# Inputs of the two-segment stream loaded during the linear attention, its last stores issued by SP, the window attention's tables loaded early

## The chip, the cores and the metric

The kernel runs on the 8 NeuronCores of one Trainium2 chip. Every core runs the same program on its own 128 latent tokens and their neighbourhood; the cores exchange nothing. The metric is the device time of the slowest core, in microseconds (us). A core has a matrix engine (TensorE, PE in the profile, its weight loads PEld), three engines for elementwise work (VectorE or DVE, ScalarE or ACT, GpSimd or POOL), a queue engine that mostly issues transfers (SyncE or SP), and 16 DMA engines.

## The reference, cut to what matters

Two layers of a diffusion backbone over 1024 latent tokens and 256 context tokens, width 1024. Layer 0 mixes by neighbourhood attention (8 heads) beside a gated linear attention that runs in both directions, layer 1 by grouped window attention with sinks and rotary positions.

```python
for i in range(DEPTH):
    hl, hc = modulate(rmsnorm(xl, ...), ...), modulate(rmsnorm(xc, ...), ...)
    if i % 2 == 0:
        yc, yl = mixer_na_gla(hc, hl, ...)      # concatenation of both mixers' heads
    else:
        yc, yl = mixer_swa(hc, hl, ..., cos, sin, need_ctx)
    xl = xl + m_l[2] * rmsnorm(yl @ w_out[i], g_mix_post[i])
    hl = modulate(rmsnorm(xl, g_ffn_pre[i]), m_l[3], m_l[4])
    xl = xl + m_l[5] * rmsnorm(conv_ffn(hl, w_up[i], conv_w[i], conv_b[i], w_down[i]), g_ffn_post[i])
    if need_ctx:                                # layer 0 alone: the same for the context
        xc = ...
return xl
```

## The kernel before

The program is a row of stages: `proj` (layer 0's input projection), `na` (neighbourhood attention), `gla` (linear attention), `body` (the two-segment stream), `swa` (window attention), `out1`, `up1`, `down1`. Each stage is one block: at its end every engine drains and all five meet at a barrier, so no instruction of a stage starts before all engines have left the one before. Stages hand their activations on through scratch tensors in HBM (`y0_d`, here the mixers' output, `proj1_d`, the projection for `swa`).

`gla_stage` walks 6 tiles of 128 tokens in each direction (`order`); backward, the 2 context tiles come first, then the 4 window tiles. Per tile PE also forms one product with a modulation tile of `w_mod` (1.5 MB each, 2 buffers), which ACT requests two products ahead (L164). `y_ev` counts the gated output tiles in `gla_sr`; SP stores them to `y0_d` in two pieces and waits for both to land (`stored`, up to L2202). The decays `la` are read for the last time by the backward scan (`scan(1)`, counted by `scanned`), which DVE does at the forward walk's first tile.

`body_stage` is one stream of steps over two segments of columns, near (388 latent tokens) and context (256): output projection (16 steps: 8 for the context, then 8 near), then the up, down and next input projections. Every step multiplies one 128x1024 block of weights. Precision is kept by three products of float32r halves, so each block passes three places: SP loads it into `raw` (3 slots, L2805), ACT rounds it (`split`, `w_hi`, L2921), DVE takes the rest (`low`, `w_lo`, L3016), then PE does 24 matmuls (L2899). The inputs `y` are cut in the same way by ACT (`y_high`), DVE and POOL (`y_low`). ACT and DVE run in program order: ahead of the loop over steps ACT does `split(0)`, eight `y_high` of the context, `split(1)`, eight `y_high` of the near segment; in step t it does `split(t + 2)` and then copies step t's result out of PSUM. `mod_derive` on DVE finishes the modulation vectors, and ACT waits for it ahead of the loop. Window attention's input comes from the last 16 jobs ("in", "query"), whose results POOL stores (L3205); at the end POOL waits for all of them.

`attention_stage` with `banded` is `swa`: SP issues the rotary tables, the 10 loads of head group 0 (queries, queries with swapped pairs, keys and swapped keys twice, values), mask and sinks, 10 loads of group 1, then 8 blocks of `w_o1`. DVE rotates group 0 when all its 10 loads have landed, POOL rotates the later groups.

The functions that the diff touches:

## Time and profile before

| | |
|---|---|
| median of 3 runs | 1611.5 us (1611.25 to 1612.37) |
| profiled execution, its own time | 1606.02 us |
| its span on the slowest core (core 6) | 1603.9 us (all cores 1599.0 to 1603.9) |
| PE busy | 1375.3 us, 86% |
| DVE, ACT, POOL busy | 796.0, 627.6, 292.5 us |
| `body`'s first transfer issued, first matmul | 679.39 us, 687.64 us |
| `swa`'s first transfer issued, first rotation | 1338.41 us, 1349.36 us |
| mean granted TensorE clock | 0.93 of full |

The profile is one execution, seen on its slowest core; its own time is the span and 2.1 us around it. Times inside the trace are from the span's start. A busy share is an average over stages with different limits, so the places above are read from the timeline, where each row gives start, length, engine, line, operation and in brackets how long the engine had been idle and what ended that. "SPq" and "ACTq" are transfers being issued.

### The profile page before, as it was taken

How to read it: one execution, taken by the hardware profiler on the slowest of the kernel's cores; microseconds unless marked ns; L12 is line 12 of the kernel's file. 1: busy time of each engine (PE TensorE's matmuls, PEld its weight loads, DVE VectorE, ACT ScalarE, POOL GpSimd, SP SyncE). 2: the span in 40 equal slices, each digit the busy share in tenths (PEclk: the TensorE clock that was granted, in tenths of full speed). 3: DMA queues.
4: the chain of work that ended last, by engine and by line, in shares of the span. 5: the costliest groups of instructions: out<-in, count | busy, mean ns of one | idle time of the engine just before them, and what ended most of it. 6: DMA issues, size and time to landing. Idle time of an engine off the chain costs nothing. (4 is left out here: it accounts for less than half of the span.)

```text
span 1603.9 us, 25259 instructions; the slowest of 8 cores (1599.0 to 1603.9 us)
## 1 busy us (share of the span) xinstructions
PE 1375.3 (86%) x9964; PEld 1234.0 (77%) x9964; DVE 796.0 (50%) x1520; ACT 627.6 (39%) x1157; POOL 292.5 (18%) x342
## 2 busy tenths in 40 slices
PE   3899999978997488669789999999998984977968
PEld 1799888866663265469789999999998883767967
DVE  1576632225542856646764454565337553734421
ACT  1574421235552542254553333344444432523310
POOL 0221100121100203112320111112324042401100
PEclk9899999989996699879899999999999997988989
DMA  9897633569825547383342222234545455336984
GB/s 270 260 294 223 187 103 97 160 199 284 259 90 156 200 160 235 119 261 134 120 133 83 90 76 89 80 128 141 167 139 132 156 183 163 112 102 193 312 267 139
DMA packets 118038, 268.45 MB, mean 167 GB/s; under 512 B 11904, under 2 KB 64544, under 8 KB 117792
## 3 DMA queue, kind: packets, MB, share of 16 engines
q1 hardware_dynamic: 89584, 214.67, 43.5%
q10 hardware_dynamic: 21840, 33.03, 6.3%
q0 software_dynamic: 6496, 19.14, 3.3%
q8 instruction: 80, 1.31, 0.3%
q14 instruction: 38, 0.31, 0.1%
HBM read 242.08 MB, written 24.72 MB: 166 GB/s over the span
## 5 line engine op out<-in xcount | busy, mean ns | idle before, releaser
L2899 PE MATMUL body_ps<-body_region,body_w_hi 128*128 128x388 f32 (+1 forms) x2496 | 534.2, 316 | 35.8 <-DVE body_w_lo L3016 18.3
L2899 PEld LDWEIGHTS body_ps<-body_region,body_w_hi 128*128 128x128 f32 x2496 | 413.5, 193 | 40.1 <-DVE body_w_lo L3016 23.3
L2899 PE MATMUL body_ps<-body_region,body_w_lo 128*128 128x388 f32 (+1 forms) x1248 | 357.1, 315 | 0.0
L1579 PE MATMUL proj_ps<-proj_area,proj_w_hi 128*128 128x512 f32 (+2 forms) x1040 | 254.1, 344 | 3.8 <-POOL proj_area L1744 3.4
L2899 PEld LDWEIGHTS body_ps<-body_region,body_w_lo 128*128 128x128 f32 x1248 | 224.6, 193 | 0.0
L3016 DVE TENSOR_TENSOR body_w_lo<-body_w_raw,body_w_hi 128x1024 fp32r<-128x1024 f32 (+1 forms) x132 | 160.2, 1215 | 82.1 <-ACT body_w_hi L2921 82.1
L1579 PEld LDWEIGHTS proj_ps<-proj_area,proj_w_hi 128*128 128x128 f32 x1040 | 182.7, 191 | 23.3 <-issue 3.7
L1579 PE MATMUL proj_ps<-proj_area,proj_w_lo 128*128 128x512 f32 (+2 forms) x520 | 167.6, 342 | 0.0
L2921 ACT ACTIVATE body_w_hi<-body_w_raw 128x1024 fp32r<-128x1024 f32 (+1 forms) x132 | 135.6, 1029 | 75.5 <-PE body_ps L2899 48.8
L3126 DVE SCALAR_TENSOR_TENSOR body_wide<-body_ps,pcol,body_wide 128x255 f32<-128x255 f32 (+1 forms) x176 | 89.3, 547 | 138.9 <-ACT body_wide L2996 137.7
L2996 ACT ACTIVATE body_wide<-body_ps,pcol 128x388 f32<-128x388 f32 (+1 forms) x88 | 51.3, 615 | 154.0 <-PE body_ps L2899 154.0
L1655 DVE TENSOR_TENSOR proj_w_lo<-proj_w_raw,proj_w_hi 128x1024 fp32r<-128x1024 f32 x57 | 69.5, 1222 | 75.8 <-ACT proj_w_hi L1595 75.7
L1579 PEld LDWEIGHTS proj_ps<-proj_area,proj_w_lo 128*128 128x128 f32 x520 | 99.3, 191 | 9.5
L1595 ACT ACTIVATE proj_w_hi<-proj_w_raw 128x1024 fp32r<-128x1024 f32 x57 | 60.1, 1055 | 85.7 <-PE proj_ps L1579 61.5
L782 PE MATMUL up_ps<-region,ring 128*128 128x130 f32 x704 | 81.4, 279 | 1.2 <-DVE region L591 1.2
L782 PEld LDWEIGHTS up_ps<-region,ring 128*128 128x128 f32 x704 | 81.2, 194 | 1.3 <-issue 1.3
L2054 DVE CUSTOM_DVE_ANT_0 na_ps_s<-na_ps_s,na_bias 128x896 f32<-128x896 f32 (+1 forms) x48 | 40.9, 893 | 47.9 <-PE na_ps_s L1925 47.9
L1616 ACT ACTIVATE proj_out<-proj_ps 128x256 f32<-128x256 f32 (+3 forms) x41 | 20.1, 491 | 88.6 <-PE proj_ps L1579 83.6
L782 PE MATMUL down_ps<-region,ring 128*128 128x128 f32 x352 | 42.0, 285 | 13.9 <-DMA region<-scratch_hid 13.9
L782 PEld LDWEIGHTS down_ps<-region,ring 128*128 128x128 f32 x352 | 41.8, 201 | 14.1 <-issue 14.1
L640 DVE SCALAR_TENSOR_TENSOR up_conv<-up_ps,pcol,up_conv 128x128 f32<-128x128 f32 x88 | 30.9, 351 | 39.0 <-ACT up_conv L525 37.3
L3196 POOL DMA_DIRECT2D scratch_hid<-body_wide x22 | 12.3, 560 | 206.2 <-DVE body_wide L3137 206.2
(338 smaller groups left out, 1916.6 us busy)
## 6 DMA issues: line engine op xcount, KB each, us to landing
body_w_raw<-in_w_up SPq DMA_DIRECT2D x60, 512.0 KB, 3.6
ring<-in_w_up SPq DMA_DIRECT2D x44, 512.0 KB, 5.7
gla_w_mod<-in_w_mod ACTq DMA_DIRECT2D x14, 1536.0 KB, 7.1
proj_w_raw<-in_w_a SPq DMA_DIRECT2D x41, 512.0 KB, 5.7
body_w_raw<-in_w_dn SPq DMA_DIRECT2D x32, 512.0 KB, 3.9
ring<-in_w_dn SPq DMA_DIRECT2D x16, 704.0 KB, 6.4
na_w_mod<-in_w_mod ACTq DMA_DIRECT2D x7, 1536.0 KB, 10.1
na_bias<-in_na_bias SPq DMA_DIRECT2D x8, 1280.0 KB, 14.5
```

What stands on the lines that cost most here:

```text
L640: dve.scalar_tensor_tensor(cv[b % 4][:, to], src(ps[b % SLOTS]), tap_of(b, tap), cv[b % 4][:, to], ALU.mult, ALU.add)\
L782: m = pe.matmul(at(b, s, lo - lo % 2, hi - lo), w[:, k * P:(k + 1) * P], h[:, K, a:a + hi - lo], start=(K == 0 and n == 0), stop=(K == kt ...
L1579: m = pe.matmul(ps[t % 3][:, at:at + n], wt[t % CUT_W][:, K * P:(K + 1) * P], h, start=(K == 0 and i == 0), stop=(K == KD - 1 and i == 2))
L1595: act.activation(w_hi[t % CUT_W][:], raw[t % RAW_W][:], ACT.Copy).then_inc(whi, 1)
L1616: return act.activation(o, i, ACT.Copy, scale=scale)
L1655: dve.tensor_tensor(w_lo[t % CUT_W][:], raw[t % RAW_W][:], w_hi[t % CUT_W][:].bitcast(F32), ALU.subtract).then_inc(wlo, 1)
L2054: dve.tensor_tensor_reduce(s, s, bias[r][:, u % 2, tile(p) % WIN_TILES, 0:n], -1.0, 3.0e38, ALU.add, ALU.min, mx[:, u % 2:u % 2 + 1]).then ...
L2899: m = pe.matmul(at(j, s), wt[n % CUTS][:, w], h[s][:, K, :], start=(opens(t, K) and i == 0), stop=(shuts(t, K) and i == 2))
L2921: act.activation(w_hi[n % CUTS][:, 0:k], raw[slot(t)][:, 0:k], ACT.Copy).then_inc(whi, 1)
L2996: m = act.activation(cv[u % 4][:, SEG[s][0]:SEG[s][1]], at(j, s), ACT.Identity, scale=tap_of(b, 1), bias=tap_of(b, 3))
L3016: dve.tensor_tensor(w_lo[n % CUTS][:, 0:k], raw[slot(t)][:, 0:k], w_hi[n % CUTS][:, 0:k].bitcast(F32), ALU.subtract).then_inc(wlo, 1)
L3126: dve.scalar_tensor_tensor(to, at(j, s, tap // 2, hi - lo - 1), tap_of(b, tap), to, ALU.mult, ALU.add).then_inc(tapped, 1)
```

## The change

It has four parts. (1) Three blocks of `body`'s weights and the context half of `y` get their own memory, which lies over `la` (`body_raw`, `body_y`); SP loads them inside `gla`, after `scanned`: the weights and the first half of `y` (neighbourhood heads) at once, the second half after the context's gated tiles are stored. (2) The last two stores of `gla` count on `y_stored`, which SP waits for inside `body`, between the two loads of the near `y`; `gla` ends without waiting for them. (3) In `body`, DVE cuts weights and context inputs before `mod_derive`, and the near `y_high` and `y_low` are done one by one in steps 0 to 7; POOL clears semaphores after its first `y_low`. (4) `swa`'s tables have memory of their own and are loaded by SP at the end of `body`; the last 4 results of `body` are stored by SP, the 12 before by POOL as hitherto; in `swa`, 4 of group 0's 10 loads are issued by ACT.

```diff
@@ gla_stage, SP
-                cut = WIN_TILES // 2
-                sp.wait_ge(y_ev, NT - cut)
-                sp.dma_start(out[:, :, cut * P:QTOK], sr[:, :, cut * P:QTOK]).then_inc(stored, 16)
-                sp.wait_ge(y_ev, NT)
-                sp.dma_start(out[:, :, 0:cut * P], sr[:, :, 0:cut * P]).then_inc(stored, 16)
-                sp.wait_ge(stored, 32)
+                sp.wait_ge(scanned, 2 * PAIRS)
+                for n in range(RAWS):
+                    sp.dma_start(net.body_raw[n][:], net.w_o0[n]).then_inc(net.body_w_in[n], 16)
+                y_ctx = net.y0_d[:, WIN:QTOK].rearrange("(k p) t -> p k t", p=P)
+                half = KD // 2
+                sp.dma_start(net.body_y[:, 0:half, :], y_ctx[:, 0:half, :]).then_inc(net.body_y_in[0], 16)
+                sp.wait_ge(y_ev, CTX_TILES)
+                sp.dma_start(out[:, :, WIN:QTOK], sr[:, :, WIN:QTOK]).then_inc(stored, 16)
+                sp.wait_ge(stored, 16)
+                sp.dma_start(net.body_y[:, half:KD, :], y_ctx[:, half:KD, :]).then_inc(net.body_y_in[1], 16)
+                for n in range(2):
+                    sp.wait_ge(y_ev, CTX_TILES + (n + 1) * WIN_TILES // 2)
+                    tiles = slice((1 - n) * WIN // 2, (2 - n) * WIN // 2)
+                    sp.dma_start(out[:, :, tiles], sr[:, :, tiles]).then_inc(net.y_stored, 16)
@@ body_stage, SP
-                load_weights(0)
                 load_y(0)
+                sp.wait_ge(net.y_stored, 32)
                 load_y(1)
-                load_weights(1)
-                load_y(2)
-                load_y(3)
-                load_weights(2)
-                load_y(4)
-                load_y(5)
...
+                sp.wait_ge(mm, first_of("in", 0))
+                for dst, src in ((net.rope_q, net.rope_q_d), (net.rope_k, net.rope_k_d), (net.swa_mask, net.swa_mask_d)):
+                    sp.dma_start(dst[:], src.rearrange("n p t -> p n t")).then_inc(net.swa_const_in, 16)
+                sp.dma_start(net.swa_sinks[:], net.swa_sink[0:1, :].to_broadcast([P, SWA_HEADS])).then_inc(net.swa_const_in, 16)
+                for n in range(LAST, len(plains)):
+                    store(sp, n).then_inc(last_stored, 16)
+                sp.wait_ge(last_stored, 16 * 4)
@@ body_stage, ACT
                 split(1)
-                for k in range(KD):
-                    y_high(0, k)
                 act.wait_ge(mod_derived, 2 + len(layer_0) + len(layer_1))
                 for t in range(S):
...
                     split(t + 2)
+                    if t < KD:
+                        y_high(0, t)
@@ body_stage, DVE
-                done = mod_derive(net, dve, 0, MOD_TILES * len(MOD_FIRST), 6 * KD, layer_0, mod_derived, 0)
-                mod_derive(net, dve, 1, 0, 6 * KD, layer_1, mod_derived, done)
                 low(0)
                 for k in range(0, KD, 2):
                     y_low(1, k)
                 low(1)
-                for k in range(0, KD, 2):
-                    y_low(0, k)
+                done = mod_derive(net, dve, 0, MOD_TILES * len(MOD_FIRST), 6 * KD, layer_0, mod_derived, 0)
+                mod_derive(net, dve, 1, 0, 6 * KD, layer_1, mod_derived, done)
@@ body_stage, POOL (LAST = len(plains) - 4)
-                        pool.dma_start(net.proj1_d[b * P:(b + 1) * P, first:first + w], plain[n % 4][:, 0:w]).then_inc(stored[n % 4], 16)
+                        if n < LAST:
+                            store(pool, n).then_inc(stored[n % 4], 16)
@@ attention_stage, banded: SP, then ACT ahead of its first work
-                    for dst, src in ((rope_q[:], net.rope_q_d), (rope_k[:], net.rope_k_d)):
-                        sp.dma_start(dst, src.rearrange("n p t -> p n t")).then_inc(const_in, 16)
-                    load(0)
-                    sp.dma_start(mask[:], net.swa_mask_d.rearrange("n p t -> p n t")).then_inc(mask_in, 16)
-                    sp.dma_start(sink_all[:], net.swa_sink[0:1, :].to_broadcast([P, SWA_HEADS])).then_inc(mask_in, 16)
+                    load_queries(sp, 0)
+                    load_keys(sp, 0, 0)
                     load(1)
...
+                else:
+                    load_keys(act, 0, 1)
+                    load_values(act, 0)
```

How the queues stand now. SP from the last load of the linear attention (`gla_sr`) to the first steps of `body`, before:

```order
L2195 DMA gla_sr<-scratch_proja 128x4x768
L2199 DMA scratch_y<-gla_sr 128x4x512
L2201 DMA scratch_y<-gla_sr 128x4x256
L2180 UNCONDITIONAL_BRANCH
L2800 UNCONDITIONAL_BRANCH
L2805 DMA body_w_raw<-in_w_o 128x1024
L2810 DMA body_whole<-scratch_y 128x2x256 x2
L2805 DMA body_w_raw<-in_w_o 128x1024
L2810 DMA body_whole<-scratch_y 128x2x256 x2
L2805 DMA body_w_raw<-in_w_o 128x1024
L2814 DMA body_wide<-scratch_y 128x4x388 x2
L2805 DMA body_w_raw<-in_w_o 128x1024 x2
```

And of the change:

```order
L2203 DMA gla_sr<-scratch_proja 128x4x768
L2207 DMA body_raw<-in_w_o 128x1024 x3
L2210 DMA body_y<-scratch_y 128x4x256
L2212 DMA scratch_y<-gla_sr 128x4x256
L2214 DMA body_y<-scratch_y 128x4x256
L2218 DMA scratch_y<-gla_sr 128x4x256 x2
L2188 UNCONDITIONAL_BRANCH
L2825 UNCONDITIONAL_BRANCH
L2834 DMA body_wide<-scratch_y 128x4x388 x2
L2830 DMA body_raw<-in_w_o 128x1024 x2
```

The branches are the block's end and the next one's start: three weight blocks and the context inputs moved ahead of them. ACT at the start of `body`, before:

```order
L2921 ACTIVATE body_w_hi<-body_w_raw 128x1024
L2928 ACTIVATE body_region<-body_whole 128x256 x8
L2921 ACTIVATE body_w_hi<-body_w_raw 128x1024
L2928 ACTIVATE body_region<-body_wide 128x388 x8
L2921 ACTIVATE body_w_hi<-body_w_raw 128x1024
L2989 ACTIVATE body_whole<-body_ps,gate 128x256
```

And of the change:

```order
L2942 ACTIVATE body_w_hi<-body_raw 128x1024
L2946 ACTIVATE body_region<-body_y 128x256 x8
L2942 ACTIVATE body_w_hi<-body_raw 128x1024 x2
L2946 ACTIVATE body_region<-body_wide 128x388
L3007 ACTIVATE body_whole<-body_ps,gate 128x256
L3008 ACTIVATE body_sq<-body_ps 128x256
```

The third block's rounding no longer stands behind the eight roundings of the near inputs. SP from the end of `body` into `swa` (`in_w_c` are `body`'s last weights), before:

```order
L2805 DMA body_w_raw<-in_w_c 128x1024 x16
L2799 UNCONDITIONAL_BRANCH
L960 UNCONDITIONAL_BRANCH
L1018 DMA swa_rope_q<-in_rope_q_d 128x2x130
L1018 DMA swa_rope_k<-in_rope_k_d 128x2x644
L978 DMA swa_q<-scratch_proj 128x2x130
L981 DMA swa_q_sw<-scratch_proj 64x2x130 x2
L985 DMA swa_k<-scratch_proj 64x644
L987 DMA swa_k_sw<-scratch_proj 32x644 x2
L985 DMA swa_k<-scratch_proj 64x644
L987 DMA swa_k_sw<-scratch_proj 32x644 x2
L988 DMA swa_vt<-scratch_proj 64x644
```

And of the change:

```order
L2830 DMA body_raw<-in_w_c 128x1024 x16
L2857 DMA rope_q<-in_rope_q_d 128x2x130
L2857 DMA rope_k<-in_rope_k_d 128x2x644
L2857 DMA swa_mask<-in_swa_mask_d 128x2x642
L2858 DMA swa_sinks<-in_swa_sink 128x16
L2822 DMA scratch_proj<-body_wide 128x256 x4
L2824 UNCONDITIONAL_BRANCH
L980 UNCONDITIONAL_BRANCH
L963 DMA swa_q<-scratch_proj 128x2x130
L966 DMA swa_q_sw<-scratch_proj 64x2x130 x2
L972 DMA swa_k<-scratch_proj 64x644
L974 DMA swa_k_sw<-scratch_proj 32x644 x2
```

The tables moved ahead of the block's end, four stores came to SP, and group 0 has 6 issues on SP, followed by group 1's.

## Rows read from the trace of the kernel before

**Rows 1.** Windows of 5 us: length, busy of PE, PEld, DVE, ACT, POOL, clock, DMA share, GB/s.

```profile
685.00:690.00 5.00, 2.19 (x8) 1.93 (x9) 1.99 (x3) 2.35 (x5) 1.54 (x2) 0.50 0.96 286
...
700.00:705.00 5.00, 2.28 (x10) 2.28 (x11) 4.69 (x6) 4.16 (x8) 1.59 (x2) 0.64 0.45 139
```

**Rows 2.** Timeline, end of linear attention: start us, us, engine, line, operation [idle before <- releaser].

```profile
675.47 0.36 SPq L2201 DMA_DIRECT2D scratch_y<-gla_sr  x1
679.39 0.35 SPq L2805 DMA_DIRECT2D body_w_raw<-in_w_o  x1
...
680.77 0.17 DVE L204 TENSOR_TENSOR gate<-mod,pcol 128x16 f32<-128x16 f32 x1
...
684.85 1.06 ACT L2921 ACTIVATE body_w_hi<-body_w_raw 128x1024 fp32r<-128x1024 f32 x1 [14.83 <-DMA body_w_raw<-in_w_o]
685.94 1.23 DVE L3016 TENSOR_TENSOR body_w_lo<-body_w_raw,body_w_hi 128x1024 fp32r<-128x1024 f32 x1 [5.00 <-ACT body_w_hi L2921]
...
687.08 0.42 DVE L3020 TENSOR_TENSOR body_region<-body_whole,body_region 128x256 fp32r<-128x256 f32 x1
...
687.64 0.77 PE L2899 MATMUL body_ps<-body_region,body_w_hi 128*128 128x256 f32 x2 [12.94 <-DVE body_region L3020]
```

**Rows 3.** Sequencer instruction at the end of the linear attention's block: ns, start.

```profile
L2180 SPq DRAIN  x1: 7/7/7, 679.2 to 679.2; - x1
```

**Rows 4.** Timeline of ACT in the body's first steps.

```profile
690.50 1.44 ACT L2928 ACTIVATE body_region<-body_whole 128x256 fp32r<-128x256 f32 x4 [1.27 <-DMA body_whole<-scratch_y]
...
695.55 1.78 ACT L2928 ACTIVATE body_region<-body_wide 128x388 fp32r<-128x388 f32 x4 [2.67 <-DMA body_wide<-scratch_y]
...
708.25 0.48 ACT L2989 ACTIVATE body_whole<-body_ps,gate 128x256 f32<-128x256 f32 x1 [4.10 <-PE body_ps L2899]
```

**Rows 5.** Timeline of PE: the body's third step, the fourth and the fifth's start.

```profile
702.72 0.80 PE L2899 MATMUL body_ps<-body_region,body_w_hi 128*128 128x256 f32 x2 [5.41 <-DVE body_w_lo L3016]
...
708.01 0.51 PE L2899 MATMUL body_ps<-body_region,body_w_hi 128*128 128x256 f32 x2
...
710.95 0.40 PE L2899 MATMUL body_ps<-body_region,body_w_hi 128*128 128x256 f32 x2
```

**Rows 6.** Timeline of ACT: a modulation tile of linear attention is requested.

```profile
591.75 0.37 ACTq L164 DMA_DIRECT2D gla_w_mod<-in_w_mod  x1
```

**Rows 7.** Timeline of PE: the product that reads that tile.

```profile
604.72 1.47 PE L172 MATMUL gla_z<-gla_w_mod,cond 128*2 128x384 f32 x16 [0.72 <-DVE mod L186]
```

**Rows 8.** DMA issues, 499 to 680 us: operation, count, KB each, median us to landing.

```profile
gla_w_mod<-in_w_mod ACTq DMA_DIRECT2D x14, 1536.0 KB, 7.1
...
scratch_y<-gla_sr SPq DMA_DIRECT2D x1, 512.0 KB, 3.5
```

**Rows 9.** Timeline of ACT: the body's last copy out of PSUM.

```profile
1331.91 0.38 ACT L3006 ACTIVATE body_wide<-body_ps 128x256 f32<-128x256 f32 x1 [2.50 <-PE body_ps L2899]
```

**Rows 10.** Sequencer instruction at the end of the body's block.

```profile
L2799 POOLq DRAIN  x1: 3248/3248/3248, 1334.9 to 1334.9; - x1
```

**Rows 11.** Timeline of SP, start of the window attention.

```profile
1338.41 0.38 SPq L1018 DMA_DIRECT2D swa_rope_q<-in_rope_q_d  x1
...
1339.36 0.46 SPq L978 DMA_DIRECT2D swa_q<-scratch_proj  x1
...
1341.81 1.23 SPq L987 DMA_DIRECT2D swa_k_sw<-scratch_proj  x2
...
1345.00 0.59 SPq L988 DMA_DIRECT2D swa_vt<-scratch_proj  x1
```

**Rows 12.** Timeline of DVE, first instruction of the window attention.

```profile
1349.36 0.43 DVE L950 TENSOR_TENSOR swa_q_sw<-swa_q_sw,swa_rope_q 128x260 f32<-128x260 f32 x1 [22.19 <-DMA swa_vt<-scratch_proj]
```

**Rows 13.** DMA issues, 1326 to 1400 us.

```profile
swa_vt<-scratch_proj SPq DMA_DIRECT2D x4, 161.0 KB, 3.8
...
scratch_y<-swa_yt SPq DMA_DIRECT2D x2, 128.0 KB, 2.2
```

**Rows 14.** Timeline of POOL: rotation of the window attention's second group.

```profile
1358.65 0.69 POOL L950 TENSOR_TENSOR swa_q_sw<-swa_q_sw,swa_rope_q 128x260 f32<-128x260 f32 x1 [4.83 <-DMA swa_vt<-scratch_proj]
```

124 lines of the change are left out of this document (73 added, 51 removed).

## The prediction, made before the changed kernel ran

> **What bounds the kernel now.** I read the page first (PE 86% busy, so time is won only where PE stands still), then the windows of 5 us, then the timeline at the two places that the diff touches. The windows show PE at half its clock and under half busy as `body` starts, while the DMA engines are 0.96 busy, and again idle for more than half of 700 to 705 [rows 1]. The timeline shows a chain of single steps. The last store of `gla` is issued at 675.47; SP waits for it to land, drains at 679.2, passes the barrier and issues the first weights at 679.39. ACT rounds them from 684.85, after 14.83 us of idleness that a DMA ended; DVE takes the rest from 685.94; the first matmul runs at 687.64 [rows 2, 3]. Then ACT, in program order, rounds the near inputs, waiting for their DMA at 695.55, ahead of the third weight block [rows 4]. PE starts its third step only at 702.72, after 5.41 us of waiting for that block [rows 5]. From there it runs through. At the window attention ACT's last copy ends at 1332.29 [rows 9], POOL drains for 3.25 us from 1334.9 [rows 10], SP issues at 1338.41 [rows 11], and DVE's first rotation starts at 1349.36 once the values, the last of the ten loads, are there [rows 12].
>
> **The start of `body`, step by step.** The store's issue ends at 675.83. A drain and the barrier cost 0.2 us between SP's drain at 679.2 and its next issue [rows 2, 3]; with 0.1 more for a drain that is not empty I start the block at 676.2. The weights and half of the context `y` are requested at the forward walk's first tile, the gated half after the backward walk's second, with four tiles to go, so all have landed and ACT starts at 676.3. Its rounding takes 1.06, DVE's rest 1.23 and its first input 0.42 [rows 2]: first matmul at 679.1, 8.5 us earlier than before. POOL's halves of the inputs are no later, as its clearing of semaphores now stands behind them.
>
> The clock decides how long the first step takes. PE has been idle or nearly so since before 675, so the granted clock is 0.50, its 1.2 GHz level [rows 1]. A context step at that level took from 702.72 to 708.01, 5.3 us; the next, at 2.4 GHz, from 708.01 to 710.95, 2.9 us [rows 5]. I take the first step wholly at the low level: it ends at 684.4, the second at 687.3, the third at 690.2.
>
> Do their weights keep up? ACT rounds eight inputs in about 2.9 us (1.44 for four, [rows 4]), so the second block is rounded by 681.4 and its rest done by 682.7. `mod_derive` took from 679.4 to 680.94 [rows 2], 1.5 us, and ACT waits for it: 684.2. Third block rounded 685.3, rest 686.5, against 687.3 wanted. This is the tightest link, with 0.8 us to spare. In the loop ACT needs 1.1 for a block, 0.45 for one near input (1.78 for four, [rows 4]) and 0.9 for the two copies out of PSUM (0.48 for the one shown, the like for its twin), 2.4 us of a 2.9 us step; DVE needs less. The fourth block is requested behind the near `y` at 679.9 (SP first waits for the last store, 3.5 us after its issue, [rows 8]). Together they are 1.3 MB, at 286 GB/s [rows 1] 4.6 us and 2 us to start: there at 686.5, wanted by ACT at 686.5. It is a link without slack on ACT's side, but with 1.2 us of slack until PE wants the block. The blocks behind it come with the context `x` (1.05 MB) and stay at most 1 us behind that schedule.
>
> So the third step ends at 690.2 instead of 708.0: **17.8 us**. ACT's copy at 708.25 is the same event [rows 4]. All that follows hangs on steps, and moves with it. Bounds: 19.5 if the clock rises during the first step, 15 if the supply of blocks falls 2 to 3 us behind.
>
> **The start of `swa`.** SP's last store can be issued at 1332.35. Stores of this size landed 2.2 us after their issue [rows 13]: 1334.55. SP's way from landing to next issue was 0.4 us at the end of `gla` (675.47 + 3.5 to 679.39, [rows 2, 8]), so SP starts at 1334.95 instead of 1338.41. POOL's drain begins after its own last store, which stands four context steps of 2.9 us before the end, and ends under PE's work. If that cover were gone it would cost the 3.25 us again. Then two table issues are gone and of ten loads SP issues six: from 1339.36 to 1343.04 before, 3.7 us [rows 11]. The sixth starts at 1338.05 and lands 3.8 us later, the median of such loads [rows 13]: 1341.85. ACT's four end their issue at 1337.5. DVE starts 7.5 us earlier than at 1349.36. Bounds: 6.3 if the bytes decide (of the 10.95 us from 1338.41 to 1349.36 only the time of the rotary tables goes, 128 partitions of 2 x 130 and 2 x 644 columns, 0.79 MB, 2.8 us at 286 GB/s), 9.1 if the last landing takes only 2.2 us, the shortest of [rows 13]. The second group's loads start as soon as SP is free, 8 us earlier than before, so POOL's rotation from 1358.65 [rows 14] is not later in relation. The four tables are requested in the last steps of `body`, where SP has nothing else to issue, and the four stores need 0.4 us each beside PE's work.
>
> Here a rule speaks against part of the gain. The rows show an issue of 0.6 us for each of the loads, so that 6.2 us pass from the first to the last of ten against 3.8 us for a landing [rows 11, 13]. The Trainium skill ("DMA: Bandwidth & Descriptors", Issuing engines are not separate DMA queues) says that DMAs issued by several engines share the same 16 DMA engines, and that issuing them concurrently saves only issue time, "usually small relative to the DMA itself". By the rows the four issues on ACT are worth 2.5 us; by the rule nearly nothing, and the sum would be 22.8 us.
>
> **The price in `gla`.** 2.1 MB more are loaded, requested at about the time of a modulation tile of 1.57 MB, at 591.75. Such tiles landed after 7.1 us [rows 8], while this one was read at 604.72 [rows 6, 7], 13 us after its request. Both transfers together are 3.67 MB, started at about 592; at 286 GB/s they end at 604.8, just as the tile is read, and if they share the engines the tile is done before the sum is. I take 0. The upper bound is all 2.1 MB as delay of the walk, 7.3 us at 286 GB/s [rows 1].
>
> **The sum.** 17.8 + 7.5 - 0 = 25.3 us. Against the profiled execution's own time, 1606.0 - 25.3 = 1580.7. The median of the runs stands 5.5 us above that execution (1611.5), so I forecast 1586.2 us. Between the two places only the order of a few instructions in the first eight steps is changed, so nothing else stands in the sum.
>
> **Rivals.** (a) The modulation tiles come late in `gla`. For it: no margin at 286 GB/s, and the next tiles are requested behind a queue that is not yet empty. Against it: a tile needs 7.1 of its 13 us, so the walk's transfers catch up within two tiles. It costs 1.5 to 7.3 us: 1587.7 to 1593.5.
>
> (b) The stream's weights become the bound once PE starts early: the gain at the first matmul is given back in steps 4 to 8. For it: 0.96 DMA share with all inputs in flight [rows 1]. Against it: 1.6 MB of them are now loaded beforehand at no cost, and PE needs 0.52 MB per 2.9 us, 180 GB/s. It costs 3 to 8 us: 1589 to 1594.
>
> (c) ACT's four issues save nothing, since the ten loads are bound by what the DMA engines can take: 2.5 us less, 1588.7. For it: all ten go through the same engines. Against it: they hold 1.06 MB, 3.7 us at 286 GB/s, less than the 6.2 us of issue. This is also what the rule of the Trainium skill named above would give.
>
> (d) Slower. PE restarts early but keeps the 1.2 GHz level. Each further context step then costs 2.4 us more (5.3 for 2.9), each near step, of 388 columns for 256, 3.6. The gain of 25.3 is used up after seven context steps (16.8) and three near ones (10.8); after all sixteen steps the cost is 45.6 and the kernel slower by 20.3: 1631.8. Against it: both restarts in the rows are back at full clock within 5.3 us [rows 1, 5].
>
> (e) No change, 1611.5: the gains are real, but a later stage waits for something that is not moved. I find no such wait; the loads of later stages are released by steps or by the stage before.
>
> **How the numbers follow.** 0.72 for my forecast (1582 to 1590 of its own), 0.10 for (a), 0.07 for (b), 0.07 for (c), 0.02 for (d), 0.02 for (e). The time is that of the forecast. The range reaches down to both upper bounds together (19.5 + 9.1 = 28.6: 1582.9, and 2.9 for an offset of profile and median that may differ: 1580) and up over most of (a), (b) and (c): 1594. A measurement tells 0.2%, 3 us, from no change. Faster 0.96, same 0.02, slower 0.02.
>
> **What would show it right or wrong.** In the changed profile, from its own last store in `gla`: the next block's first issue 0.7 us later, the first matmul 3.6 us after that store's issue, the third step's end 14.7 us after it (32.5 before), no wait of PE for `w_lo` over 1 us in steps 2 to 8; the clock at 0.50 only in the first step. In `gla`, the distance from the product at 604.72 to the last store (70.75 us) unchanged; over 1 us more means (a). From ACT's last copy in `body` to the first rotation 9.5 us (17.1 before), POOL's drain ended before that copy. The forecast falls if the fourth block lands later than 1.2 us after ACT asks for it, or if `mod_derive` moved behind the inputs keeps ACT past 686.

## The result, and the profile after

The changed kernel takes 1597.77 us (median of 5 runs) against 1611.5 for the kernel before: the ratio is 0.9911, with a 95% interval of 0.9896 to 0.9927. It is faster, by 13.7 us where I forecast 25.3, and 1597.8 lies above the range of 1580 to 1594. Runs that the comparison left out as disturbed are in none of the means below. On two other chips the changed kernel, run again, stood at 0.9893 (0.9874 to 0.9913), 0.9883 (0.9862 to 0.9905) and 0.9869 (0.9809 to 0.9929) of the kernel before.

The cores first. The profiled execution of the changed kernel took 1596.39 us; core 1 is its slowest, core 6 the one shown of before.

```profile
core 0: 1585.5 us, clock 0.936
core 1: 1594.2 us, clock 0.929
core 2: 1582.5 us, clock 0.935
...
core 6: 1588.5 us, clock 0.932
```

A difference of 10 us on one core can be the luck of that core, so I cut every core's timeline at the same six events and took means over the eight cores. The columns: from the span's start to SP's first request in the linear attention (`gla`); from there to the end of DVE's last gating of an output tile there, "the last gate" below; to the two-segment stream's first matmul; to the start of ACT's copy of its eighth step ("8 steps"); to the end of its last copy out of PSUM; to the window attention's first rotation; to the end; the span.

| kernel | to gla | gla | to 1st matmul | 8 steps | stream | to rotation | rest | span |
|---|---|---|---|---|---|---|---|---|
| before | 497.0 | 176.4 | 11.55 | 33.9 | 610.8 | 16.8 | 254.9 | 1601.4 |
| after | 498.8 | 181.7 | 4.12 | 26.5 | 611.9 | 10.5 | 255.0 | 1588.5 |
| difference | +1.8 | **+5.3** | -7.4 | -7.5 | +1.2 | -6.3 | +0.1 | -12.9 |

The gains came where they were forecast, a little smaller; 5.3 us went in the linear attention in the mean, and on every core PE waited there. The rows below are all of core 6. Its timeline in the linear attention, answering to [rows 6, 7]:

```profile
590.76 1.30 SPq L2207 DMA_DIRECT2D body_raw<-in_w_o  x3
592.10 1.14 SPq L2210 DMA_DIRECT2D body_y<-scratch_y  x1
592.50 0.37 ACTq L164 DMA_DIRECT2D gla_w_mod<-in_w_mod  x1
...
598.75 1.47 PE L172 MATMUL gla_z<-gla_w_mod,cond 128*2 128x384 f32 x16 [1.13 <-DVE mod L186]
607.95 2.74 PE L172 MATMUL gla_z<-gla_w_mod,cond 128*2 128x384 f32 x16 [3.20 <-DMA gla_w_mod<-in_w_mod]
```

The tile requested at 592.50, right behind the 2.1 MB, is read at 607.95 after PE has waited 3.20 us for it, and the product takes 2.74 us for 1.47. Its transfer is the last of these to land, 15.4 us after its request, where the tile of [rows 6] landed after 7.1 (DMA issues, count, KB, us to landing):

```profile
gla_w_mod<-in_w_mod ACTq DMA_DIRECT2D x1, 1536.0 KB, 15.4
```

The windows of that stretch (columns as in [rows 1]):

```profile
590.00:595.00 5.00, 4.42 (x48) 2.83 (x44) 3.89 (x12) 2.58 (x4) 0.00 (x0) 1.00 0.93 255
595.00:600.00 5.00, 3.13 (x44) 1.63 (x43) 4.80 (x11) 2.06 (x2) 0.00 (x0) 1.00 0.97 281
600.00:605.00 5.00, 4.61 (x55) 3.59 (x51) 4.75 (x7) 1.11 (x3) 3.44 (x1) 1.00 0.98 283
605.00:610.00 5.00, 2.05 (x16) 0.40 (x16) 3.76 (x12) 1.48 (x1) 3.18 (x1) 0.75 1.00 361
```

The DMA engines never rest, and PE, idle in the last window, falls to its 1.2 GHz level there (0.75 is the mean of both levels). The other cores waited 3.0 to 5.0 us. From the product to the last store it is now 72.4 us where the forecast named 70.75, unchanged, and over 1 us more as the sign of rival (a). In the kernel before, the first of these windows reads:

```profile
590.00:595.00 5.00, 4.64 (x47) 3.09 (x51) 3.82 (x13) 2.70 (x4) 0.00 (x0) 1.00 0.59 182
```

The start of the two-segment stream, answering to [rows 2, 4, 5]:

```profile
680.33 0.36 SPq L2218 DMA_DIRECT2D scratch_y<-gla_sr  x1
681.08 3.04 SPq L2834 DMA_DIRECT2D body_wide<-scratch_y  x2
681.11 1.06 ACT L2942 ACTIVATE body_w_hi<-body_raw 128x1024 fp32r<-128x1024 f32 x1 [6.23 <-PEq L2188]
...
683.34 3.56 DVE L3038 TENSOR_TENSOR body_region<-body_y,body_region 128x256 fp32r<-128x256 f32 x4
684.44 0.76 PE L2920 MATMUL body_ps<-body_region,body_w_hi 128*128 128x256 f32 x2 [4.87 <-DVE body_region L3038]
...
689.45 1.06 ACT L2942 ACTIVATE body_w_hi<-body_raw 128x1024 fp32r<-128x1024 f32 x1 [3.88 <-DVE gate L204]
...
693.97 1.06 ACT L2942 ACTIVATE body_w_hi<-body_raw 128x1024 fp32r<-128x1024 f32 x1 [2.41 <-DMA body_raw<-in_w_o]
...
696.43 0.47 PE L2920 MATMUL body_ps<-body_region,body_w_hi 128*128 128x256 f32 x2 [1.04 <-DVE body_w_lo L3034]
```

The block starts 0.75 us after the last store's issue and PE 4.1 us after it (0.7 and 3.6 forecast). ACT is held until 689.45, as DVE's `mod_derive` now ends there. That is 8.4 us after the block's first issue, where the forecast had 8.0 and named 9.8 (686 on its own time scale, with the block starting at 676.2) as a sign of being wrong: this sign did not come. Another one did: the fourth block lands 2.41 us after ACT asks for it, where 1.2 was the limit, and PE, which runs through until 695.4, waits 1.04 for its remainder ahead of the fourth step. The third step's end stands 15.1 us behind the store's issue (14.7 forecast, 32.5 before), so at this event core 6 has gained 17.4 us of the 17.8. ACT's copy of it can't be used as its end here: ACT is behind PE. The windows:

```profile
685.00:690.00 5.00, 5.00 (x27) 5.00 (x27) 4.35 (x16) 1.11 (x2) 1.62 (x2) 0.55 0.88 254
690.00:695.00 5.00, 5.00 (x45) 5.00 (x45) 1.90 (x3) 2.59 (x6) 0.00 (x0) 1.00 0.98 301
695.00:700.00 5.00, 3.96 (x34) 3.78 (x33) 4.33 (x5) 3.99 (x9) 1.64 (x1) 1.00 1.01 316
```

The first step runs at the low level, the second at 2.4 GHz.

ACT is behind PE at the eighth step too. PE's ninth step is the first of 388 columns; the kernel before, then the changed one:

```profile
722.21 0.52 PE L2899 MATMUL body_ps<-body_region,body_w_hi 128*128 128x388 f32 x2
722.41 0.47 ACT L2989 ACTIVATE body_whole<-body_ps,gate 128x256 f32<-128x256 f32 x1 [1.12 <-PE body_ps L2899]
```

```profile
710.74 0.52 PE L2920 MATMUL body_ps<-body_region,body_w_hi 128*128 128x388 f32 x2
711.88 0.46 ACT L3007 ACTIVATE body_whole<-body_ps,gate 128x256 f32<-128x256 f32 x1
```

Before, the copy starts 0.20 us behind PE's ninth step on every core; in the changed kernel 0.71 us in the mean and up to 1.13, as ACT, in program order, first waits for a weight block and rounds it and a near input. So the table puts 0.5 us too much into "8 steps" and as much too little into "stream". By PE's own event the ninth step starts 29.9 us after the last gate for 45.3, 15.4 us earlier, and the rest of the stream takes 612.7 for 611.0.

From the last copy out of PSUM to the first rotation, answering to [rows 9, 11, 12]:

```profile
1320.78 0.38 ACT L3024 ACTIVATE body_wide<-body_ps 128x256 f32<-128x256 f32 x1 [2.46 <-PE body_ps L2920]
1321.19 0.32 SPq L2822 DMA_DIRECT2D scratch_proj<-body_wide  x1
1323.29 0.37 SPq L963 DMA_DIRECT2D swa_q<-scratch_proj  x1
...
1325.29 0.62 ACTq L977 DMA_DIRECT2D swa_vt<-scratch_proj  x1
1325.66 1.23 SPq L974 DMA_DIRECT2D swa_k_sw<-scratch_proj  x2
1326.94 0.59 SPq L963 DMA_DIRECT2D swa_q<-scratch_proj  x1
...
1332.11 0.43 DVE L951 TENSOR_TENSOR swa_q_sw<-swa_q_sw,rope_q 128x260 f32<-128x260 f32 x1 [15.35 <-DMA swa_k_sw<-scratch_proj]
```

And the drains at the end of the stream's block (ns, start), answering to [rows 10]:

```profile
L2824 POOLq DRAIN  x1: 2924/2924/2924, 1319.6 to 1319.6; - x1
L2824 ACTq DRAIN  x1: 413/413/413, 1320.8 to 1320.8; - x1
L2824 SPq DRAIN  x1: 7/7/7, 1323.1 to 1323.1; - x1
```

SP requests 2.13 us after the copy's end, where 2.66 were forecast, but the first rotation stands 8.8 us behind that request, where 6.9 were forecast. POOL's drain still takes 2.92 us and ends at 1322.5: after the last copy, where the forecast had it ended before, and on this core only 0.6 us ahead of SP's (2.0 to 3.5 us on the others). It starts that late because POOL waits for its last store, which is issued at 1311.04 and lands 7.9 us later. It is hidden, but not by much.

### The profile page after: what moved, and what is told of

Its sections match the earlier page's. It is cut to its first block and busy times, and to the rows that moved or that the text cites. A ratio compares the mean times of both kernels' runs of the same rounds, so it can differ in the third digit from the quotient of the medians.

```text
span 1594.2 us, 25258 instructions; the slowest of 8 cores (1582.5 to 1594.2 us)
## 1 busy us (share of the span) xinstructions
PE 1382.1 (87%) x9964; PEld 1240.1 (78%) x9964; DVE 795.4 (50%) x1520; ACT 627.8 (39%) x1157; POOL 293.2 (18%) x338
## 5 line engine op out<-in xcount | busy, mean ns | idle before, releaser
L3034 DVE TENSOR_TENSOR body_w_lo<-body_raw,body_w_hi 128x1024 fp32r<-128x1024 f32 (+1 forms) x132 | 159.9, 1212 | 84.0 <-ACT body_w_hi L2942 83.8
L2942 ACT ACTIVATE body_w_hi<-body_raw 128x1024 fp32r<-128x1024 f32 (+1 forms) x132 | 135.7, 1029 | 78.7 <-PE body_ps L2920 45.2
L782 PE MATMUL down_ps<-region,ring 128*128 128x128 f32 x352 | 41.1, 281 | 12.9 <-DMA region<-scratch_hid 12.9
## 6 DMA issues: line engine op xcount, KB each, us to landing
na_w_mod<-in_w_mod ACTq DMA_DIRECT2D x7, 1536.0 KB, 10.1
na_bias<-in_na_bias SPq DMA_DIRECT2D x8, 1280.0 KB, 14.9
```

Source lines behind the costliest of these rows:

```text
L782: m = pe.matmul(at(b, s, lo - lo % 2, hi - lo), w[:, k * P:(k + 1) * P], h[:, K, a:a + hi - lo], start=(K == 0 and n == 0), stop=(K == kt ...
L2942: act.activation(w_hi[n % CUTS][:, 0:k], raw[slot(t)][:, 0:k], ACT.Copy).then_inc(whi, 1)
L3034: dve.tensor_tensor(w_lo[n % CUTS][:, 0:k], raw[slot(t)][:, 0:k], w_hi[n % CUTS][:, 0:k].bitcast(F32), ALU.subtract).then_inc(wlo, 1)
```

## The experiments

Theory A: the 2.1 MB at that moment hold up a modulation tile. The rival B is everything else that the change does in the linear attention. First, the same bytes later:

```diff
                 sp.wait_ge(scanned, 2 * PAIRS)
-                for n in range(RAWS):
-                    sp.dma_start(net.body_raw[n][:], net.w_o0[n]).then_inc(net.body_w_in[n], 16)
-                sp.dma_start(net.body_y[:, 0:half, :], y_ctx[:, 0:half, :]).then_inc(net.body_y_in[0], 16)
                 sp.wait_ge(y_ev, CTX_TILES)
                 sp.dma_start(out[:, :, WIN:QTOK], sr[:, :, WIN:QTOK]).then_inc(stored, 16)
+                for n in range(RAWS):
+                    sp.dma_start(net.body_raw[n][:], net.w_o0[n]).then_inc(net.body_w_in[n], 16)
+                sp.dma_start(net.body_y[:, 0:half, :], y_ctx[:, 0:half, :]).then_inc(net.body_y_in[0], 16)
```

> The changed kernel, but SP requests the three weight blocks and the first half of y (2.1 MB) only after the two context tiles are gated and their store is issued, some 70 us later in the linear attention, behind the last modulation tile. Same bytes, same buffers, same places in memory. Theory A (the 2.1 MB in flight hold up a modulation tile, PE waits for it and falls back to its 1.2 GHz level): the linear attention, from SP's first request to DVE's last gate, goes from 181.7 us (mean of the cores) back to 176.4, the product that took 2.74 us takes 1.47 again, and the total is 5 us below the changed kernel's 1597.8: 1592 to 1593.5. Rival B (the 5.3 us come from what else changed in that stage: the decays' new place in memory, a third store, the second half of y loaded among the window tiles): the stage stays at 181.7 and the total at 1597 to 1599. Both expect the start of the two-segment stream unchanged, since all has landed before it.

Linear attention: 175.7 us. Ratio to the kernel before 0.9838 (0.9796 to 0.9881), median 1594.21. The mean span of the cores over the runs is 1583.5 us, 22.0 below before's 1605.5. (The expected total was named for the first chip; on this one the kernel before stands at 1623.) No core waits for a tile any more. The bytes are requested 67 us later, as the last tile lands. On core 6 the product of that place:

```profile
601.00 1.47 PE L172 MATMUL gla_z<-gla_w_mod,cond 128*2 128x384 f32 x16 [0.72 <-DVE mod L186]
```

Second, the bytes alone, put into the kernel before, which doesn't use them:

```diff
+                sp.wait_ge(scanned, 2 * PAIRS)
+                for n in range(3):
+                    part = la[n // 2][:].rearrange("p a t -> p (a t)")[:, (n % 2) * KD * P:(n % 2 + 1) * KD * P]
+                    sp.dma_start(part, net.w_o0[n]).then_inc(extra, 16)
...
+                sp.dma_start(part, net.y0_d[0:NAW, WIN:QTOK].rearrange("(k p) t -> p k t", p=P)).then_inc(extra, 16)
                 cut = WIN_TILES // 2
...
                 sp.wait_ge(stored, 32)
+                sp.wait_ge(extra, 64)
```

> The kernel before, with one thing added: SP loads the same 2.1 MB (three weight blocks, half of the context y) at the same moment as the changed kernel, into the memory of the decays, which are no longer read; nobody uses them, and everything later is as before. It computes the same outputs. Theory A (the bytes alone do it): the linear attention goes from 176.4 to about 181.7 us, and the total from 1611.5 to 1615 to 1618. Rival B (memory places, stores and waits do it): 176.4 and 1611 to 1612. A third possibility, that half of it is each, would show as 179.

Linear attention: 180.9 us, +4.5; mean span over the runs +4.1 us; the timed ratio, 1.0000 (0.9951 to 1.0048), is too wide to tell. The product on core 6:

```profile
605.65 2.74 PE L172 MATMUL gla_z<-gla_w_mod,cond 128*2 128x384 f32 x16 [4.63 <-DMA gla_w_mod<-in_w_mod]
```

All eight cores wait for that tile, 1.7 to 4.6 us. Theory A holds and B falls: the bytes alone make the loss, 4.5 us where the changed kernel has 3.6 to 5.3 in its four profiles, and moving them alone takes it away. Third, how many bytes:

```diff
                 sp.wait_ge(scanned, 2 * PAIRS)
-                for n in range(RAWS):
-                    sp.dma_start(net.body_raw[n][:], net.w_o0[n]).then_inc(net.body_w_in[n], 16)
                 sp.dma_start(net.body_y[:, 0:half, :], y_ctx[:, 0:half, :]).then_inc(net.body_y_in[0], 16)
                 sp.wait_ge(y_ev, CTX_TILES)
                 sp.dma_start(out[:, :, WIN:QTOK], sr[:, :, WIN:QTOK]).then_inc(stored, 16)
+                for n in range(RAWS):
+                    sp.dma_start(net.body_raw[n][:], net.w_o0[n]).then_inc(net.body_w_in[n], 16)
```

> The changed kernel with only the first half of the context y (0.52 MB) requested at the early moment, and the three weight blocks (1.57 MB) behind the context's gated store. It sizes the delay by the bytes. Theory A as a queue: what is in flight is served at some 270 GB/s, the tile is late by the bytes ahead of it less the slack. With 2.1 MB PE waited 2.5 us longer than before, so the slack is 7.7 - 2.5 = about 5 us of transfers, 1.4 MB; 0.52 MB are within it, and the linear attention takes 176 to 176.5 us with no wait of PE for a modulation tile over 0.3 us. A theory in which any transfer beside the tile delays it in proportion (requests taken in turns by the 16 engines) gives a quarter of the 5.3 us, 177 to 177.7.

176.2 us, and no wait of PE for a tile on any core. On core 6:

```profile
608.79 1.47 PE L172 MATMUL gla_z<-gla_w_mod,cond 128*2 128x384 f32 x16 [0.72 <-DVE mod L186]
```

The delay is not in proportion to the bytes: a half megabyte fits into the slack and costs nothing. On core 6 the tile lands 8.8 us after its request, for 7.1 and 15.4, and is still in time.

Two kernels on the start of the stream. In the first ACT waits for the modulation vectors later:

```diff
-                act.wait_ge(mod_derived, 2 + len(layer_0) + len(layer_1))
                 for t in range(S):
...
                     if t < KD:
                         y_high(0, t)
+                    if t == 0:
+                        act.wait_ge(mod_derived, 2 + len(layer_0) + len(layer_1))
```

> The changed kernel, but ACT waits for the modulation vectors only after it has rounded the third weight block and the first near input. Theory C (the third block's rounding, held by that wait until 689.45 in the profile of the changed kernel, delays the steps behind it): ACT rounds it 3 us earlier, its wait for the fourth block is longer, PE's waits in steps 3 to 8 shrink from 1 to 2 us to under 0.5, the eighth copy comes 1 to 2 us earlier after the last gate (30.6 now) and the total falls by 1 to 2 us. Rival D (the fourth block's transfer decides, behind 0.8 MB of near y and beside the rest): PE's one wait of about 1 us stays, and the total is the changed kernel's within 0.5 us.

The eighth copy comes 30.3 us after the last gate. The late preload, which has the changed kernel's stream, stands at 30.1 on the same chip. Theory C falls: nothing is gained, and PE's gap of 0.4 to 1.7 us ahead of the fourth step stays on four cores.

In the second SP requests the fourth weight block ahead of the near `y`:

```diff
+                raw_free(sp, 0)
+                load_weights(RAWS)
                 load_y(0)
                 sp.wait_ge(net.y_stored, 32)
                 load_y(1)
...
                 for t in range(RAWS, S):
-                    raw_free(sp, t - RAWS)
-                    load_weights(t)
+                    if t > RAWS:
+                        raw_free(sp, t - RAWS)
+                        load_weights(t)
```

> The changed kernel, but SP requests the fourth weight block ahead of the near y (as soon as the first block's remainder is taken, about 2.5 us after the block's start) instead of behind it; the near y comes that much later. Theory D (the fourth block's late landing is what PE waits for): ACT's wait for it, 2.4 us on the slowest core, is gone, PE's wait of 1 us in the fourth step too, total 1 to 1.5 us below the changed kernel. Theory C (the third block is held by the modulation vectors on DVE): no change within 0.5 us. Against both: the near inputs now land later than ACT wants them in steps 0 to 3, ACT waits there instead, and the time is 1 to 3 us worse.

31.2 us against 30.3 for the kernel above, on the same chip. The gap ahead of the fourth step is gone except for 0.2 us on one core, but others of 0.2 to 1.4 us stand 15 to 21 us after the first matmul, in the steps behind. It has no timed ratio. In the next the second half of the near `y` comes later:

```diff
                 load_y(0)
-                sp.wait_ge(net.y_stored, 32)
-                load_y(1)
...
                     load_weights(t)
+                    if t == 5:
+                        sp.wait_ge(net.y_stored, 32)
+                        load_y(1)
```

> The changed kernel, but the second half of the near y (0.8 MB) is requested behind the sixth weight block instead of ahead of the fourth. Theory D' (the bytes in flight at the stream's start make the fourth and fifth blocks late): PE's waits of about 1 us in the fourth step, on five of eight cores, are gone and the eighth copy comes 0.8 to 1 us earlier after the last gate (29.7 for 30.6), total 1 us better, which the timing alone can't show and the trace can. Rival (the steps are slower for another reason: the late first step of the clock, ACT's order): 30.6 stay. If the half comes too late for ACT's inputs in steps 4 to 7, the eighth copy comes later than now.

Worse: 33.0 us against 31.1 for the changed kernel on that chip; six cores now have gaps 20 to 25 us after the first matmul, up to 4.05 us. (The gap ahead of the fourth step, of which the expectation spoke, was on three cores of the first profile, not five.) And the context's x later, on top of the late preload:

```diff
-                x_loads = {4: (1, 0, 4), 5: (1, 4, 8), ...}
+                x_loads = {6: (1, 0, 4), 7: (1, 4, 8), ...}
```

> The late preload, and in the two-segment stream the context's x (1.05 MB) is requested behind the seventh and eighth weight block instead of the fifth and sixth. Theory D'' (the DMA engines are 0.9 busy in the stream's first 26 us, and what is in flight makes the fourth and fifth block late): the waits of PE of about 1 us at the fourth step are gone, the eighth copy comes 29.7 us after the last gate for 30.1 to 31. Rival (the block is requested when its slot comes free and needs its landing time whatever else is in flight): nothing changes. If x is wanted before it lands, POOL waits for it, and the near steps behind are later.

Worse again: 32.0 us against 30.1 for the late preload on that chip; 0.8 us of this is ACT's copy being later behind PE, whose ninth step comes 1.1 us later. The gaps ahead of the fourth step, which should have gone, stay on two cores (2.5 and 0.8 us). The new ones stand 26 to 30 us after the first matmul, where the moved loads are. Core 2 has one long gap of each kind; its waits from 678 to 712 (in all, times, longest):

```profile
ACT body_w_hi L2942 <- DMA body_raw<-in_w_o: 10.1, 5, 3.9
...
PE body_ps L2920 <- DVE body_w_lo L3034: 2.5, 1, 2.5
PE body_ps L2920 <- ACT body_sq L3008: 2.2, 1, 2.2
```

In the three kernels that move a load, gaps appear in later steps, and the stretch is longer than with the changed kernel's order, which none that I tried beats. What the traces show of the gap ahead of the fourth step is this: in the changed kernel's first profile the fourth block took 9.4 to 9.8 us to land on the three cores where PE waited (below, core 6), and 5.5 to 8.9 on the five others.

```profile
body_raw<-in_w_o SPq DMA_DIRECT2D x1, 512.0 KB, 9.8
```

The same holds in the ten other profiles with this start of the stream: every such gap over 0.3 us stands on a core whose fourth block took 8.7 us or more. With the fourth block requested first the gap goes. So the late block makes the gap. Why it is late on some cores and not on others stays open: the DMA engines are about 0.9 busy in these 26 us on all of them, which speaks for the supply of bytes and is only argued. In six of the eleven profiles the four longest landings stand one in each pair of neighbouring cores (0 and 1, 2 and 3, and so on), where chance would give two or three: a weak hint at something that a pair shares, which no run tests.

Then the window attention. The changed kernel again, as the measure:

> The changed kernel itself, unedited, as the measure for the other kernels of this chip. By the first measurement: 13 to 15 us below the kernel before, the linear attention 181 to 182 us from SP's first request to the last gate, the first matmul of the two-segment stream 4.1 us after that gate, the eighth copy 30.6 after it, the first rotation of the window attention 10.5 us after the last copy out of PSUM. If these four lengths come out within 0.7 us again, they are the kernel's and not that execution's.

Its four lengths: 180.7, 4.12, 31.1 and 10.1 us. The linear attention is 1.0 us off the first measurement, more than the 0.7 that I allowed, the others 0.6 at most. Time: 1614.95 against 1632.22.

```diff
                     load_keys(sp, 0, 0)
+                    sp.wait_ge(ld[0], 16 * N_LD)
                     load(1)
```

> The changed kernel, but in the window attention SP waits until all ten loads of head group 0 have landed before it requests group 1's. Theory E (group 1's 1.06 MB, requested right behind SP's six loads and before the end of ACT's four, share the DMA engines with the loads on which DVE waits): last copy to first rotation falls from 10.5 to 8.5 to 9 us, and the total by about that much, unless POOL's rotation of group 1 becomes late, for which PE has the units of group 0 as cover. Rival F (group 0's own landing times and issues set it): 10.5 us stay, and the total is unchanged or up to 2 us worse because group 1 is later.

From the last copy to the first rotation 9.45 us: -0.6, less than Theory E's 1.5 to 2. Ratio 0.9895 (0.9864 to 0.9926), not to be told from the changed kernel's 0.9893.

```diff
-                    load_queries(sp, 0)
-                    load_keys(sp, 0, 0)
+                    load(0)
                     load(1)
...
-                else:
-                    load_keys(act, 0, 1)
-                    load_values(act, 0)
```

> The changed kernel, but all ten loads of head group 0 are issued by SP, none by ACT. By the rows of the kernel before, in which the four issues in question took about 2.5 us of SP, the first rotation comes 2 to 2.5 us later after the last copy: 12.5 to 13 us for 10.5, and the total rises as much. The rival is that the loads are bound by the DMA engines and the issues cost nothing: 10.5 us and the same total. The Trainium skill, in DMA: Bandwidth & Descriptors (Issuing engines are not separate DMA queues), says that issuing from several engines saves only issue time, usually small beside the DMA itself, which would be this rival.

11.0 us: +0.95, ratio 0.9889 (0.9867 to 0.9912). With all on SP, on core 4 the last of the ten is issued at 1335.50 and the rotation starts 3.1 us later:

```profile
1335.50 0.59 SPq L977 DMA_DIRECT2D swa_vt<-scratch_proj  x1
...
1338.56 0.43 DVE L951 TENSOR_TENSOR swa_q_sw<-swa_q_sw,rope_q 128x260 f32<-128x260 f32 x1 [15.97 <-DMA swa_vt<-scratch_proj]
```

In the changed kernel, run again on that chip, on the same core SP's last pair of group 0 is issued from 1338.07, and the rotation starts 5.5 us later:

```profile
1338.07 1.23 SPq L974 DMA_DIRECT2D swa_k_sw<-scratch_proj  x2
...
1343.62 0.43 DVE L951 TENSOR_TENSOR swa_q_sw<-swa_q_sw,rope_q 128x260 f32<-128x260 f32 x1 [15.41 <-DMA swa_k_sw<-scratch_proj]
```

Issued closer together, the loads land later: of 2.5 us of issue about 1 us arrives. The measured price, 0.95 us, lies between the two, nearer to the rule of the Trainium skill ("DMA: Bandwidth & Descriptors", Issuing engines are not separate DMA queues) than to the rows: by that rule issuing from several engines saves only issue time, usually small.

Both useful edits together, beside the changed kernel, the late preload and the kernel with 0.5 MB early on one chip:

> The changed kernel once more, unedited, on the same chip as the next three, so that they can be compared with it. By two measurements it stands 0.989 of the kernel before, and its linear attention takes 181 us.

> The changed kernel with the 2.1 MB requested behind the context's gated store, as in the first experiment, now beside the changed kernel on one chip. Theory A: 5 to 6 us below it (about 0.986 of the kernel before), with the linear attention at 175.5 to 176.5 us. If the runs differ by under 2 us, the wait in the linear attention was on the slowest core's path only in part.

> Both edits that the traces bear out: the 2.1 MB requested behind the context's gated store, and in the window attention group 1's loads only after group 0 has landed. From the parts: 5.5 us for the first, 0.6 us for the second (last copy to first rotation 10.1 to 9.45), 6 us below the changed kernel in all. The second part alone is below what the timing can tell, and could be given back if POOL's rotation of group 1, some 5 us later relative to group 0's, is waited for by PE: then the total is that of the late preload or up to 1 us above.

| kernel | gla | to rotation | mean span over the runs | ratio to before |
|---|---|---|---|---|
| changed | 180.2 | 9.9 | 1604.5 | 0.9883 (0.9862 to 0.9905) |
| late preload | 176.5 | 9.9 | 1601.9 | 0.9870 (0.9849 to 0.9892) |
| 0.5 MB early, rest late | 176.2 | 9.8 | 1600.9 | 0.9873 (0.9852 to 0.9893) |
| late, and group 1 later | 176.2 | 9.3 | 1602.8 | 0.9877 (0.9849 to 0.9904) |

Before's mean span there is 1623.4. The late preload saves 3.7 us in its stage and 2.6 in the mean span, less than the 5 to 6 expected. Its ratio isn't told apart from the changed kernel's; the stage lengths are. So that the late preload shortens the whole kernel is likely, but not shown. The second edit takes 0.6 us off the stretch to the rotation, as it did alone, and adds nothing that shows in the total. Against the kernel before, every one of these is faster. To see whether the stages keep their lengths, all three once more on one chip:

> The kernel before, unedited, with a trace on the same chip as the next three: until now the lengths of its stages are known from one execution on another chip. If they are the kernel's own, the linear attention takes 176.4 us again, the eighth copy comes 45.5 us after the last gate and the first rotation 16.8 us after the last copy, each within 0.7 us.

> The changed kernel, unedited, beside the kernel before on one chip. Its three lengths stand at 180.2 to 181.7, 30.6 to 31.2 and 10.0 to 10.5 us. The parts sum to -5 + 14.5 + 6.5 = 16 us. If the stretches between those places are as long as before, the mean of the cores falls by 16 us, if the granted clock in the steps between changes with what stands ahead of them, by more or less than that, and the difference stands between the eighth copy and the last one, or behind the first rotation.

> The 2.1 MB requested behind the context's gated store, as before. The linear attention is 4 to 5 us shorter than the changed kernel's. If the gain arrives in full, the mean of the cores is 4 to 5 us lower as well; on one chip it was 5.0, on another 2.6, where the stretch from the eighth copy to the last one had become 2.6 us longer.

| kernel | gla | to 1st matmul | 8 steps | stream | to rotation | span |
|---|---|---|---|---|---|---|
| before | 176.3 | 11.5 | 33.2 | 610.3 | 17.2 | 1600.7 |
| changed | 179.9 | 4.12 | 25.9 | 612.1 | 10.2 | 1585.1 |
| late preload | 176.2 | 4.12 | 26.0 | 613.4 | 10.2 | 1581.7 |

The stages' lengths of before are its own. The changed kernel gains 15.6 us in these executions: +3.6, -7.4, -7.3, +1.8 and -7.0 in the five stretches, and +0.7 in the others. The late preload is 3.4 below it in these executions, and 1.2 in the mean span over the timed runs (1584.6 for 1585.8). Timed, the ratios were 1.0007 (0.9966 to 1.0048), 0.9869 (0.9809 to 0.9929) and 0.9890 (0.9856 to 0.9925): those two can't be told apart.

## Why the prediction was wrong, by its own steps

The sign and the places were right, the size was not. In means over the cores the forecast of 25.3 and the measured 12.9 us are 12.4 apart: 5.3 in the linear attention, 2.4 at the start of the stream, 1.2 at the window attention, 1.7 in the long part of the stream (both parts of the stream by PE's ninth step), 1.8 ahead of everything that was changed.

**The price in `gla`, taken as 0, is the step that failed.** It measured 5.3 us, and 3.6 in the later pair on one chip, and rival (a), given 0.10, is what happened. Alone it would have left the time at 1591.5, inside the range; together with the smaller misses below it did not. Two things were wrong in it. I counted the 2.1 MB and one tile, 3.67 MB, ending at 604.8. But from the first of these requests to the product, 590.76 to 607.95, the windows' rates give 255 x 4.2 + 281 x 5 + 283 x 5 + 361 x 2.9 = 4.9 MB: 1.3 MB more, from the tile requested at 585.91 and still landing, and from the one at 600.29. In a stage that always has a tile in flight, the neighbours belong in the sum. And I let the tile finish ahead of that sum; it was the last to be there. Then the wait had a second price: relative to the stage's start the product begins 2.9 us late (109.3 for 106.4), and takes 1.27 us more at the 1.2 GHz level. That is 4.2 of core 6's 4.6. My upper bound of 7.3 held. In the later pair the waits were 2.0 to 3.6 us.

**The start of the stream, 17.8 forecast, 15.4 measured** at PE's ninth step (14.9 at ACT's copy of the eighth). 1.5 us of the miss is no mechanism: core 6, the slowest, was chosen for the rows, and its way from gate to ninth step before was 46.8 us where the eight cores' mean is 45.3. The first matmul came 0.5 us later than worked out: DVE's first input remainder, beside POOL's, took 0.95 us for the 0.42 of [rows 2]. All four took 3.56 us, where my times left 4 x 0.42 = 1.7; through `mod_derive` this held ACT only 0.4 us longer than forecast, and the run with the wait moved gained nothing. The eight steps took 25.8 us in the mean for the 25.6 of my step times (5.3 + 7 x 2.9), with 0.6 us of waits among them: the fourth block's link "without slack" was late by 2.41 us for ACT on core 6 and cost PE 1.0 to 1.4 us on three cores. The 4.6 us and 2 us in which I had it land became 9.8. The forecast that the clock returns after one step was right, and (d) did not occur. Of (b) these 0.6 us occurred, far under its price of 3 to 8.

**The start of `swa`, 7.5 forecast, 6.3 measured.** SP's earlier start was worth 4.0 us for 3.5, since the last store landed in 1.7 us. Of ACT's four issues I took 2.5 us and 0.95 arrived, so rival (c) was nearer on that price. Group 1's requests, which now follow directly, cost 0.6 more; I had seen only that they come earlier. The three sum to -1.6 for the -1.2 measured, and 0.4 us stays unexplained.

**The rest.** The long part of the stream, from PE's ninth step to the last copy, takes 610.5 to 611.8 us in the three profiles that start it late, and 612.5 to 615.9 in the seven on the same three chips that start it early. On the cores whose granted clock over the whole span was 0.926 or more it is 610.9 and 612.8 in the mean. PE's waits in it sum there to 17.0 and 17.3 us, and the clock that was not granted to 17.1 and 18.6 us. So the longer stretch goes with a lower granted clock more than with waits. Why the clock is lower I have not tested, and it stays open. The 1.8 us ahead of the linear attention stand in instructions that are not changed, and were 0.8 in the later pair; I take them for scatter. My offset of 5.5 us between profiled execution and median was that execution's luck: for the changed kernel it was 1.4. So the profiled executions differ by 9.6 us, their means over the cores by 12.9 and the medians by 13.7, and no one execution's time would have done as a measure.

## What to carry to other kernels

A transfer requested early is free only if the queue of bytes at that moment has room: add up all that is in flight from the request on, what was asked for before it and what will be asked for before it has landed, and put the preload where the stream of tiles has ended (here, 67 us later, as the last tile landed, it cost its stage nothing; the gain in the total is not told apart from noise). Price the lateness of a producer twice, once as PE's wait and once as what PE runs at the lower clock behind it. Take the length of a stage from all cores, not from the slowest one's, and end it at an event of the engine that sets the pace, as another engine's can lag behind it.

## What the runs showed of the hardware

- DVE and POOL side by side on remainders of 128x256: four on DVE took 3.56 us, 0.89 each, where one took 0.42 in [rows 2]; POOL's four took 3.76. The Trainium skill ("SBUF — State Buffer", SBUF: two separate sides) says that a DVE operation with two SBUF inputs and a GpSimd operation hold one pair of ports in turn, each for its whole length, if the latter reads SBUF. These rows agree with it in direction: side by side DVE's operations take twice their time, and POOL's 0.9 us where one took 0.73 in the kernel before (at 689.30). A pair of them takes 0.89 us, less than 0.42 + 0.73 = 1.15, so neither waits for the whole recorded length of the other. I had not used it in the forecast.
- A modulation tile alone moved at 376 GB/s in the kernel before (window from 587.3 to 589.4, DMA share 1.05); with the 2.1 MB beside them the windows above show 255 to 283 GB/s at 0.93 to 0.98. A full share is not one rate.
- POOL's drain behind its stores took 2.92 us also where its last store stood four steps before the end. It was off the path because it began earlier, not because it became shorter.
- What PE runs at the lower clock behind a wait varies. Behind the waits of 3.0 to 5.0 us in the first profile of the changed kernel the product took 2.74 us on all eight cores. Behind two shorter ones of nearly the same length, 1.72 and 1.75 us (cores 3 and 2 of the kernel before with the extra bytes), it took 1.47 and 2.34 us.
